# Splitting attention results into high and low parts pair by pair of heads

**Profiler page.** How to read it: one execution, slowest core, us unless ns; L and a number is a source line. 1 busy time by engine, 2 the same in 40 slices (tenths; PEclk the granted TensorE clock), 3 DMA queues, 4 the chain that set the end, 5 groups by cost and what they waited for, 6 DMA issues and landing times.

```text
span 2747.2 us, 39546 instructions
## 1 busy us (share of the span) xinstructions
PE 2666.8 (97%) x14450; PEld 2318.1 (84%) x14450; DVE 1782.5 (65%) x2072; ACT 1223.1 (45%) x1456; POOL 11.6 (0%) x15
## 2 busy tenths in 40 slices
PE   6999999999999999999999899999879999999998
PEld 6999999999887888888888788887768888888886
DVE  6766653545776777777777676885666565656565
ACT  4444444454454444444444544455444443444343
POOL 0000000000000000000000000000000000000000
PEclk9999998999999999999999999999989999999999
DMA  6865554455788777777777577773646666666663
GB/s 215 262 209 165 154 169 122 150 190 182 241 268 259 251 252 251 248 250 250 253 250 247 156 231 217 214 222 132 209 136 228 209 209 220 208 212 209 209 217 133
DMA packets 304408, 577.52 MB, mean 210 GB/s; under 512 B 17584, under 2 KB 27968, under 8 KB 304016
## 3 DMA queue, kind: packets, MB, share of 16 engines
q1 hardware_dynamic: 303392, 571.58, 65.6%
q0 software_dynamic: 880, 4.02, 0.5%
HBM read 573.42 MB, written 2.11 MB: 209 GB/s over the span
## 4 chain that ended last, share of the span: by engine, by line
PE 90%; DVE 4%; DMA 2%; ACT 2%; issue 2%; SPq 0%; DVEq 0%; ACTq 0%
PE acc L1086 82%; PE W L1086 6%; DMA raw<-in_w_out 1%; PE W L1149 1%; DVE wlo L1525 1%; DMA raw<-in_w_ffn_in 1%; DVE adaacc L1547 1%; ACT whi L510 1%; ACT arena L546 0%; PE W L1255 0%; DVE hL L1586 0%; PE acc L1375 0%; DMA arena<-in_xT 0%; DVE arena L1622 0%; DVE arena L2119 0%
## 5 line engine op out<-in xcount | busy, mean ns | idle before, releaser
L1525 DVE TENSOR_TENSOR wlo<-raw,whi 128x1024 fp32r<-128x1024 f32 x888 | 1080.9, 1224 | 803.6 <-ACT whi L510 800.9
L510 ACT ACTIVATE whi<-raw 128x1024 fp32r<-128x1024 f32 x888 | 935.2, 1059 | 1218.8 <-PE acc L1086 1013.0
L1086 PE MATMUL acc<-whi,hH 128*128 128x512 f32 x1952 | 533.8, 395 | 9.3 <-issue 6.4
L1086 PE MATMUL acc<-whi,hL 128*128 128x512 f32 x1952 | 523.4, 390 | 0.0
L1086 PE MATMUL acc<-wlo,hH 128*128 128x512 f32 x1952 | 522.8, 390 | 0.0
L1086 PEld LDWEIGHTS acc<-whi,hL 128*128 128x128 f32 x1952 | 367.0, 188 | 77.9
L1086 PEld LDWEIGHTS acc<-wlo,hH 128*128 128x128 f32 x1952 | 366.9, 188 | 77.2
L1086 PEld LDWEIGHTS acc<-whi,hH 128*128 128x128 f32 x1952 | 361.9, 189 | 81.1 <-issue 10.6
L1547 DVE SCALAR_TENSOR_TENSOR adaacc<-raw,cs,adaacc 128x512 f32<-128x512 f32 x360 | 269.8, 749 | 8.7 <-DMA raw<-in_w_ada 1.9
L1086 PE MATMUL acc<-whi,yH 128*128 128x512 f32 x864 | 235.6, 395 | 4.8 <-issue 4.8
L1086 PE MATMUL acc<-wlo,yH 128*128 128x512 f32 x864 | 232.1, 391 | 0.0
(11 more groups left out here) (197 smaller groups left out, 1465.3 us busy)
## 6 DMA issues: line engine op xcount, KB each, us to landing
raw<-in_w_in SPq DMA_DIRECT2D x264, 512.0 KB, 4.4
raw<-in_w_ada SPq DMA_DIRECT2D x192, 512.0 KB, 4.7
raw<-in_w_ffn_in SPq DMA_DIRECT2D x176, 512.0 KB, 4.6
raw<-in_w_up SPq DMA_DIRECT2D x128, 512.0 KB, 4.5
raw<-in_w_down SPq DMA_DIRECT2D x128, 512.0 KB, 4.2
raw<-in_w_ffn_out SPq DMA_DIRECT2D x88, 512.0 KB, 4.7
raw<-in_w_out SPq DMA_DIRECT2D x32, 512.0 KB, 4.8
raw<-in_w_o SPq DMA_DIRECT2D x32, 512.0 KB, 4.5
```

Source lines behind the costliest of these rows:

```text
L510: act.activation(whi[:, v], raw[:, s], ACT.Copy).then_inc(S("w_hi"), 1)
L1086: return pe.matmul(o, l, r, start=start, stop=stop, skip_group_check=True)
L1525: dve.tensor_tensor(wlo[:, v], raw[:, s], whi[:, v].bitcast(F32), ALU.subtract)\
```

**Old kernel.**

| what | value |
|---|---|
| time, median of three runs | 2746.28 us (2742.32 to 2750.71) |
| the profiled execution: time, span | 2749.1 us, 2747.2 us |
| TensorE matmul busy | 2666.8 us (97%) |
| VectorE, ScalarE busy | 1782.5 us (65%), 1223.1 us (45%) |
| TensorE idle in its projection line and put down to "issue" | 11.2 us, 3 times, longest 6.1 us |
| ScalarE idle ahead of the exponential in a steady slot of `om` | 2.27 us |

**Task.**

```python
# block 1
y_a = hgrn2_mixer(q_a, f_a, i_a, g_a, lower_bounds[l], hgrn_out_gain[l])
y_b = chunked_relpos_attention(q_b, k_b, v_b, q_gain[l], k_gain[l], rel_bias[l])
merged = (gate_a * jnp.einsum('btc,cd->btd', y_a, w_proj_a[l])
          + gate_b * jnp.einsum('btc,cd->btd', y_b, w_proj_b[l]))
x = x + jnp.einsum('btd,de->bte', merged, w_out[l])
...
# block 2
o_n = nsa_mixer(q_n, k_c, v_c, k_s, v_s, k_w, v_w, g_n, ...)
o_m = moba_mixer(q_m, k_m, v_m, cos, sin)
o = jnp.concatenate([o_n, o_m], axis=-1) @ w_o[l]
x = x + gate_m[:, None, :] * rms_norm_2(o, post_norm_mix[l])
```

**Change tried.** Each pair of heads is split by itself. ScalarE makes the high part of a pair (128 x 512) in the slot in which the pair's second head is copied out, VectorE the low part in the slot after that, and for the last pairs of `on` and `om` at the end of the stage. TensorE's projection of `yb`, `on` and `om` waits ahead of unit u for pair u instead of waiting ahead of unit 0 for all. The three whole-tile copies and the three whole-tile subtractions of `yb`, `on` and `om` are gone; the split of `ob` (the HGRN2 result, `y_hi`, `y_lo`) stays.

```diff
@@ -326,7 +326,16 @@
             jobs.append(("causal", qm[:, hd], km[:, hd], [vmv[:, t, h * P:(h + 1) * P] for t in range(TT)],
                          om[:, hd], 2 * H + h, True, True, None))
         N_M = len(jobs)
-        last_of = {j[5]: n for n, j in enumerate(jobs) if j[7]}
+        pair_of = {n: j[5] // 2 for n, j in enumerate(jobs) if j[7] and j[5] % 2}
+        attended = [yb, on, om]
+
+        def pair_dst(p, fills):
+
+            return fills[p // 4][:, p % 4 * 2:p % 4 * 2 + 2]
+
+        def pair_src(p):
+
+            return tiles(attended[p // 4])[:, p % 4 * 2:p % 4 * 2 + 2]
 
         def parts(kind):
 
@@ -707,6 +716,14 @@
                     act.wait_ge(S("att_pv"), n - 3 + 1)
                     act.activation(y, W[:, 3, (head % 2) * T:(head % 2 + 1) * T], ACT.Copy)\
                        .then_inc(S("att_y"), 1)
+                    if n - 3 in pair_of:
+                        p = pair_of[n - 3]
+                        act.wait_ge(S("att_y"), 2 * p + 2)
+                        if p == 0:
+                            act.wait_ge(S("w_used"), PHASES["gate_b"][0])
+                        if p == 8:
+                            act.wait_ge(S("w_used"), PHASES["wo"][0])
+                        act.activation(pair_dst(p, (yH, yH, hH)), pair_src(p), ACT.Copy).then_inc(S("pair_hi"), 1)
                 if n0 <= n - 2 < n1:
                     m = n - 2
                     width = parts(jobs[m][0])[1][1]
@@ -734,14 +751,8 @@
                 group(4, hooks={2: slot(i, 0, N_B)})
 
             sg = lambda i: sgb[:, i * 1024:(i + 1) * 1024]
-            def yb_hi():
-                act.wait_ge(S("w_used"), PHASES["gate_b"][0])
-                act.wait_ge(S("att_y"), H)
-                act.activation(yH[:], tiles(yb), ACT.Copy).then_inc(S("y_hi"), 1)
             for i in range(4):
                 hooks = {2: slot(4 + 2 * i, 0, N_B), 6: slot(5 + 2 * i, 0, N_B)}
-                if i == 3:
-                    hooks[6] = yb_hi
                 if i:
                     hooks[3] = gate_sig(22 + i - 1, PHASES["gate_b"][0] + 8 * i, sg(i - 1), 16 + 4 * (i - 1))
                 group(hooks=hooks)
@@ -952,8 +963,6 @@
             evac_copy(gg + 10, v2 + 96, halfv(vmv, 1), "vm_in", True)()
             att(n, N_B, N_N)
             assert n == N_N + 2
-            act.wait_ge(S("att_y"), 2 * H)
-            act.activation(yH[:], tiles(on), ACT.Copy).then_inc(S("y_hi"), 1)
             pl.g += 1
             n = N_N
             gw, vw = PHASES["wo"][1], PHASES["wo"][0]
@@ -974,8 +983,6 @@
             wo_copy(3)()
             att(n + 1, N_N, N_M)
             assert n + 1 == N_M + 2
-            act.wait_ge(S("att_y"), 3 * H)
-            act.activation(hH[:, 0:8], tiles(om), ACT.Copy).then_inc(S("om_hi"), 1)
             pl.g += 1
             def square_o(c):
                 def run():
@@ -1307,19 +1314,23 @@
             group(8, hH, hL, (("gate_in", 1),), hooks={1: head_sum(1), 4: head_spread(1), 6: head_sum(2)})
             group(8, hH, hL, (("gate_in", 2),), hooks={1: head_spread(2), 7: slot(0, 0, N_B)})
 
-            def y_ready(index):
+            def y_ready(u):
+
+                if u == 0:
+                    pe.wait_ge(S("y_lo"), 1)
+
+            def pair_ready(first):
                 def run(u):
-                    if u == 0:
-                        pe.wait_ge(S("y_lo"), index)
+                    pe.wait_ge(S("pair_lo"), first + u + 1)
                 return run
             for i in range(4):
-                group(4, yH, yL, (("gate_in", 3 + i) if i < 2 else ("pa_in", i - 1),), ready=y_ready(1),
+                group(4, yH, yL, (("gate_in", 3 + i) if i < 2 else ("pa_in", i - 1),), ready=y_ready,
                       hooks={3: slot(i + 1, 0, N_B)})
             for i in range(4):
                 group(8, hH, hL, (("pa_in", 3 + i) if i < 2 else ("gate_in", 5 + i - 2),),
                       hooks={3: slot(5 + 2 * i, 0, N_B), 7: slot(6 + 2 * i, 0, N_B)})
             for i in range(4):
-                group(4, yH, yL, (("gate_in", 7 + i) if i < 2 else ("pb_in", i - 1),), ready=y_ready(2))
+                group(4, yH, yL, (("gate_in", 7 + i) if i < 2 else ("pb_in", i - 1),), ready=pair_ready(0))
 
             def merged_ready(u):
                 if u % 2 == 0:
@@ -1458,18 +1469,15 @@
                 for u in at:
                     hooks[u] = slot(n, N_N, N_M)
                     n += 1
-                group(4, yH, yL, frees[i:i + 1], "B", ready=y_ready(3), hooks=hooks)
+                group(4, yH, yL, frees[i:i + 1], "B", ready=pair_ready(4), hooks=hooks)
             assert n == N_M + 3
             frees = (("wo_in", 3), ("wo_in", 4), ("o_sum", 1), ("o_sum", 2))
 
             pl.phase("wo")
 
-            def om_ready(u):
-                if u == 0:
-                    pe.wait_ge(S("om_lo"), 1)
             for i in range(4):
                 hooks = {2: lambda: spread(i, 1)} if i < 2 else {}
-                group(4, hH, hL, frees[i:i + 1], "B", ready=om_ready, hooks=hooks)
+                group(4, hH, hL, frees[i:i + 1], "B", ready=pair_ready(8), hooks=hooks)
             modulated(3, acc[:, (PHASES["ffn2"][1] + 1) % 2])
 
             def turn_square(n, h):
@@ -1782,15 +1790,15 @@
                            .then_inc(S("hn_done"), 1)
                 return run
 
-            def y_low(n, src):
-                dve.wait_ge(S("y_hi"), n)
-                dve.tensor_tensor(yL[:], tiles(src), yH[:].bitcast(F32), ALU.subtract).then_inc(S("y_lo"), 1)
+            def y_low():
+                dve.wait_ge(S("y_hi"), 1)
+                dve.tensor_tensor(yL[:], tiles(ob), yH[:].bitcast(F32), ALU.subtract).then_inc(S("y_lo"), 1)
 
             def also(*fs):
                 return lambda: [f() for f in fs]
 
             group()
-            group(hooks={0: head_rec(0), 3: head_apply(0), 5: also(lambda: y_low(1, ob), head_rec(1))})
+            group(hooks={0: head_rec(0), 3: head_apply(0), 5: also(y_low, head_rec(1))})
             group(hooks={0: head_apply(1), 2: head_rec(2), 5: head_apply(2)})
 
             def att(n, n0, n1):
@@ -1824,6 +1832,14 @@
                     dve.wait_ge(S("att_max"), n + 1)
                     dve.tensor_scalar(stat[:, 1, r], stat[:, 0, r], -1.0 if kind == "bias" else -SCALE, None, ALU.mult)\
                        .then_inc(S("att_neg"), 1)
+                if n0 <= n - 4 < n1 and n - 4 in pair_of:
+                    pair_low(pair_of[n - 4])
+
+            def pair_low(p):
+
+                dve.wait_ge(S("pair_hi"), p + 1)
+                dve.tensor_tensor(pair_dst(p, (yL, yL, hL)), pair_src(p), pair_dst(p, (yH, yH, hH)).bitcast(F32),
+                                  ALU.subtract).then_inc(S("pair_lo"), 1)
 
             def slot(n, n0, n1):
                 return lambda: att(n, n0, n1)
@@ -1854,8 +1870,6 @@
                 hooks = {2: slot(4 + 2 * i, 0, N_B), 6: slot(5 + 2 * i, 0, N_B)}
                 if i == 0:
                     hooks[3] = by_gate_a(3)
-                if i == 3:
-                    hooks[7] = lambda: y_low(2, yb)
                 group(hooks=hooks)
 
             def merged_low(c):
@@ -2065,7 +2079,7 @@
             for u in range(4):
                 lo(1)
                 att(n + u, N_B, N_N)
-            y_low(3, on)
+            pair_low(7)
             pl.g += 1
             n = N_N
             for i in range(1, 4):
@@ -2076,8 +2090,7 @@
             att(n, N_N, N_M)
             lo(2)
             att(n + 1, N_N, N_M)
-            dve.wait_ge(S("om_hi"), 1)
-            dve.tensor_tensor(hL[:, 0:8], tiles(om), hH[:, 0:8].bitcast(F32), ALU.subtract).then_inc(S("om_lo"), 1)
+            pair_low(11)
             pl.g += 1
 
             def wo_add(i):
```

**Predicted.** TensorE, busy 97% of the span, was taken to bound the kernel. Two stops and their slow units, 4.8 + 2.5 + 6.05 + 2.2 = 15.5 us, less about 1 us, gave 2732 us, range 2725 to 2740.

**Outcome.** Run time stayed within half a per cent, down by 0.49%.

The kernel took 2729.1 us (median of seven runs, 2728.4 to 2735.9) against 2745.6 us before in the same series. The medians differ by 16.5 us. The ratio of the runs is 0.9951, with a 95% interval from 0.9936 to 0.9966: that is 13.5 us, and 9.3 to 17.6 us, so the size of the gain is known to a few microseconds only.

A forecast was written before the change was run, and what follows sets the result against it.

The forecast's parts named there:

- The stops: Ahead of the output projection's two halves, TensorE idles 4.81 and 6.05 us for whole-result splits; both stops should go entirely.
- The slow units: The first projection unit after each stop takes 5.26 and 4.93 us, against 2.76 for the next; 2.5 and 2.2 us gained.
- The copies and subtractions of pairs: Twelve smaller ones inside the attention slots, about 0.6 and 0.7 us each; VectorE's 2.00 us idle holds a subtraction.
- The forecast way to slower: Copies precede transposed probabilities on ScalarE; twelve pairs each delaying TensorE 1.3 us plus a slow unit: about 2750 us; slower 0.02.
- the last pair of heads: At both output-projection halves, ready about 2 us after its head; its unit comes fourth, some 8 us after the first.
- VectorE falling behind in the second half: VectorE, with adaptive-modulation work besides, follows an earlier TensorE; about 1 us of the second gain taken off.
- That `yb`, the biased attention's result, gains nothing: The projection of the biased attention shows no such stop and gains nothing; the first block's handover stays as it is.

**Why the prediction was right, and where a step was off.**

The main cause: TensorE no longer stands still ahead of the two halves of the second block's output projection, and no longer runs its first unit after each stop at the lower clock. In the traces that gives 7.45 us at the first half and 8.40 us at the second, 15.85 us in all. With only these two results, `on` and `om`, split and awaited by pairs, the kernel took 2728.3 us, against 2731.3 us with the whole change beside it and 2745.8 us before.

- The stops were forecast to go entirely, 4.8 and 6.05 us. They did: the trace of the changed kernel has the projection's first product right behind the last weighted values at both halves. Counted with the end of those values, which the projection now overlaps, it is 5.15 us at the first half (7.45 us in all less 2.30 us of the unit) and 6.30 us at the second (8.40 less 2.10).
- The slow units were forecast at 2.5 and 2.2 us. They gave 2.30 us (5.26 to 2.96) and 2.10 us (4.93 to 2.83). That they come from the clock was shown by giving TensorE, in the kernel before, products in the stops whose result is overwritten: the units then took 2.82 and 2.84 us, and the stretches around them had a granted clock of 1.00 in place of 0.82. The kernel took 2741.5 us against 2745.5, although the handover stayed whole. The Trainium skill ("TensorE: Matmul & The Clock Gate", "HAM oscillation — how this bites in real kernels") has the same pattern for waits on DMA: a drop to the lower rate at each wait, paid again each time. The two slow units of before, one after each stop, agree with it.
- The copies and subtractions of pairs were forecast to fit into the slots at 0.6 and 0.7 us. They measured 0.63 and 0.69 us; VectorE's idle time fell from 2.00 to 1.41 us, and from the second unit of the first half to the last weighted values of `om` it was 53.82 us before (1877.32 to 1931.14) and 53.62 us after (1866.13 to 1919.75). The forecast way to slower, every pair delaying TensorE by its copy and subtraction and a slow unit, doesn't show in this stretch, which holds three pairs of `om`, nor in the whole time.
- Off: the last pair of heads was said to be ready about 2 us after its head. That holds at the first half (1863.52 to 1865.34, 1.8 us), not at the second (1920.56 to 1924.38, 3.8 us), where an evacuation and modulation sums stand ahead. It cost nothing because its unit begins only at 1930.29 us. With the pairs split early but TensorE waiting for all four at once it did cost: stops of 1.93 and 4.02 us with slow units, and 2741.7 us against 2745.5 before. So most of the gain hangs on waiting by pairs, not on the early splitting alone.
- Off: 1 us was taken off for VectorE falling behind in the second half. The traces show no such loss: the two halves give 15.85 us, and from the second unit of the second half to the end of the span it is 804.3 us before and 804.2 after. The medians are too coarse to tell: they differ by 16.5 us in the first series (2745.6 to 2729.1) and by 14.5 us, the forecast's own figure, in another (2745.8 to 2731.3). So the forecast of 2732 us lies near both times, 2.9 and 0.7 us above them, though this term was not needed.
- That `yb`, the biased attention's result, gains nothing held as far as the runs show: with its split left whole and only `on` and `om` by pairs, the kernel took 2728.3 us, not more than the 2731.3 us of the whole change. With `yb` alone by pairs it took 2742.6 us against 2745.5 before (ratio 0.999, 0.998 to 1.000), and both stops of TensorE kept their 4.81 and 6.05 us.

**What to carry to other kernels.**

Where the busiest engine waits for a whole tile that it reads piece by piece, let the pieces be handed over as they finish and wait for each where it is read: here the first three units covered the handover of the fourth, and VectorE had idle time for the pieces (2.00 us in a slot, for 0.69). Waiting for all pieces at the first unit gave back most of the gain. Count a stop of TensorE with the slow stretch behind it, here over a third as much again (4.4 us behind 11.45 us of standing still).

**What the runs showed of the hardware.**

A stop of only 1.93 us, with all four pairs awaited at once, was also followed by a slow unit: 4.42 us, against 2.96 us without a stop. From 1864 to 1866 us, the stretch in which that stop begins, TensorE was busy for only 0.70 us. The granted clock was still 1.00 there, 0.74 from 1866 to 1868 us and 0.50, the lower level, from 1868 to 1870 us. The changed kernel has the same small products and the same wait of 0.47 us ahead of its first unit, but no stop, and its clock stayed at 1.00 (1862 to 1870 us).

The kernel before and the one with added products in the stops have the same instructions up to the first stop. Yet one profiled execution reached the last weighted values of `on` at 1866.56 us and the other at 1860.38, a scatter of 6.2 us that is over a third of the gain measured here. Half of it arose in one stretch in which TensorE was never idle, from the start of a run of 32 products of one column each to the next run of 32 products of 128 columns. It took 15.28 us in the kernel before (465.65 to 480.93) and 12.21 us in the other (463.78 to 475.99). The granted clock was 0.90 from 460 to 470 us and 0.76 from 470 to 480 us in the one, and 1.00 in both stretches in the other. So here the clock fell without a stop, and only in one of the two executions. Sites are therefore compared from landmark to landmark, not by their times from the start.
